# Eight more places for raw weights, lent by later stages through one table, and the first two blocks of x taken in halves

**Profiler page.** One profiled execution on the slowest core, in us unless ns is written; L12 is line 12 of the kernel. 1 busy time (PEld: TensorE's weight loads), 2 busy tenths in 40 slices (PEclk: granted clock), 3 DMA queues, 4 the chain that ended last, 5 costly groups with the idle time before them and its releaser, 6 DMA issues.

```text
span 354.1 us, 4402 instructions; the slowest of 8 cores (349.7 to 354.1 us)
## 1 busy us (share of the span) xinstructions
PE 342.0 (97%) x1612; PEld 274.1 (77%) x1612; DVE 279.0 (79%) x333; ACT 246.2 (70%) x332; POOL 1.0 (0%) x7
## 2 busy tenths in 40 slices
PE   6899999999899999999999999999999999999896
PEld 6688778888788888888887677787878888887663
DVE  1899489877986565457589966989999998889873
ACT  3994659757964364533959688777889888777770
POOL 0000000000000000000000000000000000000000
PEclk9699999999999999999999999999999999999999
DMA  7998334350687855644558999999999999999941
GB/s 185 321 288 232 111 118 122 118 162 15 194 231 235 244 166 169 174 132 120 180 159 269 306 330 341 328 327 308 338 336 317 331 334 313 347 317 340 311 169 59
DMA packets 23637, 83.21 MB, mean 235 GB/s; under 512 B 2752, under 2 KB 3136, under 8 KB 23616
## 3 DMA queue, kind: packets, MB, share of 16 engines
q1 hardware_dynamic: 22752, 81.47, 73.0%
q10 hardware_dynamic: 864, 1.46, 1.5%
HBM read 82.40 MB, written 0.52 MB: 234 GB/s over the span
## 4 chain that ended last, share of the span: by engine, by line
PE 75%; DVE 14%; DMA 7%; issue 2%; ACT 1%; DVEq 0%; SPq 0%; ACTq 0%
PE ps L972 22%; PE ps L974 21%; PE ps L973 21%; DVE w_lo L699 9%; DMA w_raw<-wt 5%; DMA wa_raw<-wga 2%; PE ps L1001 1%; PE ps L1002 1%; PE ps L1239 1%; PE ps L1229 1%; PE ps L1262 1%; PE ps L1210 1%; PE ps L1207 1%; PE ps L1063 1%; DVE t_e L772 1%
## 5 line engine op out<-in xcount | busy, mean ns | idle before, releaser
L699 DVE TENSOR_TENSOR w_lo<-w_raw,w_hi 128x1024 fp32r<-128x1024 f32 (+1 forms) x79 | 92.6, 1205 | 10.6 <-ACT w_hi L475 10.4
L475 ACT ACTIVATE w_hi<-w_raw 128x1024 fp32r<-128x1024 f32 (+1 forms) x79 | 80.3, 1043 | 21.2 <-PE ps L974 17.7
L475 ACT ACTIVATE w_hi<-w_more 128x1024 fp32r<-128x1024 f32 x35 | 36.7, 1060 | 9.0 <-DMA w_more<-wt 5.4
L699 DVE TENSOR_TENSOR w_lo<-w_gt,w_hi 128x1024 fp32r<-128x1024 f32 x34 | 40.4, 1219 | 3.1 <-ACT w_hi L475 3.0
L699 DVE TENSOR_TENSOR w_lo<-w_more,w_hi 128x1024 fp32r<-128x1024 f32 x35 | 41.0, 1218 | 0.6 <-ACT w_hi L475 0.4
L475 ACT ACTIVATE w_hi<-w_gt 128x1024 fp32r<-128x1024 f32 x34 | 35.9, 1061 | 7.8 <-PE ps L974 4.7
L972 PE MATMUL ps<-w_hi,xo_hi 128*128 128x512 f32 x96 | 38.8, 404 | 0.0
L973 PE MATMUL ps<-w_lo,xo_hi 128*128 128x512 f32 x96 | 37.6, 392 | 0.0
L974 PE MATMUL ps<-w_hi,xo_lo 128*128 128x512 f32 x96 | 37.6, 391 | 0.0
L972 PE MATMUL ps<-w_hi,act_u_hi 128*128 128x512 f32 x64 | 25.9, 405 | 2.4 <-DVE w_lo L699 2.2
L972 PE MATMUL ps<-w_hi,act_h_hi 128*128 128x512 f32 x64 | 25.9, 405 | 0.4 <-DVE act_h_lo L942 0.4
(11 more groups left out here) (210 smaller groups left out, 664.0 us busy)
## 6 DMA issues: line engine op xcount, KB each, us to landing
w_raw<-wt SPq DMA_DIRECT2D x71, 512.0 KB, 6.0
w_more<-wt SPq DMA_DIRECT2D x35, 512.0 KB, 19.2
w_gt<-wt SPq DMA_DIRECT2D x34, 512.0 KB, 18.6
w_raw<-xt SPq DMA_DIRECT2D x8, 512.0 KB, 7.4
w_raw<-xh SPq DMA_DIRECT2D x8, 448.0 KB, 5.5
x_res<-x_own ACTq DMA_DIRECT2D x1, 512.0 KB, 8.5
wa_raw<-wa ACTq DMA_DIRECT2D x1, 256.0 KB, 4.9
const<-consts ACTq DMA_DIRECT2D x1, 256.0 KB, 5.8
```

The costliest lines, as they stand in the source:

```text
L475: a.activation(w_hi[:, m % SLOTS, 0:size], raw_piece(n, size), ACT.Copy).then_inc(hi_done, 1)
L699: v.tensor_tensor(w_lo[:, s, 0:size], raw_piece(w_at(m), size), w_hi[:, s, 0:size].bitcast(F32), ALU.subtract).then_inc(lo_done, 1)
```

**Timings so far.**

- median of 3 runs: 356.85 us (356.81 to 357.01)
- profiled execution, by the clock of the runs: 355.9 us
- its span, slowest core (3): 354.1 us; all cores 349.7 to 354.1
- PE busy: 342.0 us (97%)
- DVE (VectorE) / ACT (ScalarE) busy: 279.0 (79%) / 246.2 (70%)
- load queue: 81.5 MB, 73% of 16 DMA engines' span
- granted PE clock, mean of core 3: 0.990

**Task.**

```python
hn = rmsnorm(h, norm_mix[l])
proj = hn @ w_in[l]
(gq, gk, gv, gg, ga, sq, sk, sv, gate_a, gate_b) = jnp.split(proj, split_at, axis=-1)
y_gla = gla_branch(gq, gk, gv, gg, ga, w_alpha2[l], b_alpha[l], gla_norm[l]) @ w_branch_gla[l]
y_swa = swa_branch(sq, sk, sv, swa_q_norm[l], swa_k_norm[l], swa_sinks[l]) @ w_branch_swa[l]
merged = jax.nn.sigmoid(gate_a) * y_gla + jax.nn.sigmoid(gate_b) * y_swa
h = h + (merged @ w_out[l]).astype(h.dtype)
hm = rmsnorm(h, norm_mlp[l])
u = jnp.square(jax.nn.relu(hm @ w_up[l]))
h = h + (u @ w_down[l]).astype(h.dtype)
```

**Modification.**

1. **Places by a table.** LIVES gives each group of raw places its tile, its count and the first and last n that may use it; for each n the free place that has been out of use longest is taken. New are three places in w_gates (in x's low half, beyond what the G steps hold; later the space of silu, gate_a and o_tok), usable once K 3 is done and up to the GG 1 step's first piece; and, once G 7 is done, one for good (w_more 11, "tail"), two in the space of probT up to GA 0's second half, and two in that of act_o up to BS 0's second half; act_o's two come back when BG is done. w_more grows from 9 to 12 places. o_tok and gate_b swap their space. There are 26 places in the last stages, not 23.
2. **Waits for it.** SyncE waits for K 3 and for G 7 before the first use of the new groups, and for BG 1 before act_o's. ScalarE waits before its work in GG 0, PT 0 and OT for the low half of the last piece in the borrowed space (`emptied`).
3. **The start.** The key weights w0 come second in the queue, before x1, and in halves: columns 0 to 511 (the blocks k = 0 to 3) before x1, the rest before x2. xg_hi and xg_lo of x0 and x1, and w0's high and low halves, are made in halves of 512 columns. low_rank does the matmuls with xg_hi first, then those with xg_lo, each waiting only for its half; `first_block(k)` does block k of K 0 for k = 0, 1 right after low_rank(k), first what needs only w0's high half. Squares of x0 and x2 move one block later on ScalarE, and neg_sink moves behind on VectorE.
4. **KT 3.** SQ 1 is cut after one piece and not after two, so KT 3 comes one piece earlier; VectorE prepares one piece less ahead of it.

```diff
-         ("EX", 3), ("SQ", 0, 2, 4), ("SQ", 1, 0, 2), ("KT", 3), ("SQ", 1, 2, 4), ("QN", 0),
+         ("EX", 3), ("SQ", 0, 2, 4), ("SQ", 1, 0, 1), ("KT", 3), ("SQ", 1, 1, 4), ("QN", 0),
...
+def after(step):
+
+    return KB + FIRST[step] + takes(step) + AHEAD
...
-NEW_SLOTS = {KB + FIRST[("GA", 0, 0, 2)] + 3: ("gt", RAWS_GT), KB + FIRST[("BS", 0, 0, 2)] + 4: ("state", RAWS_STATE),
-             KB + FIRST[("BS", 0, 2, 4)] + 10: ("prob", RAWS_PROB), KB + FIRST[("BS", 0, 2, 4)] + 14: ("probT", RAWS_PROBT)}
...
+LIVES = {"raw": ("w_raw", 0, RAWS, 0, KB + PIECES),
+           "gates": ("w_gates", 0, 3, after(("K", 3)), KB + FIRST[("GG", 1, 0, 4)]),
+           "tail": ("w_more", 11, 1, after(("G", 7)), KB + PIECES),
+           "probT0": ("w_more", 7, 2, after(("G", 7)), KB + FIRST[("GA", 0, 2, 4)]),
+           "act_o0": ("w_more", 9, 2, after(("G", 7)), KB + FIRST[("BS", 0, 2, 4)]),
+           "gt": ("w_gt", 0, RAWS_GT, after(("V", 1, 2, 4)), KB + PIECES),
+           "state": ("w_more", 0, 3, after(("OG", 0)), KB + PIECES),
+           "prob": ("w_more", 3, 4, after(("PT", 3)), KB + PIECES),
+           "probT": ("w_more", 7, 2, after(("PV", 1)), KB + PIECES),
+           "act_o": ("w_more", 9, 2, after(("BG", 1, 2, 4)), KB + PIECES)}
...
+    _s = min((i for i in range(len(HOMES)) if _n <= HOMES[i][4]), key=lambda i: _free[i])
     SLOT.append(_s)
-    _last[_s] = _n
+    _free[_s] = _n + 1
...
-    if step in (("BG", 1, 0, 2), ("MT", 0), ("MT", 1), ("O", 1, 1, 2), ("HT", 0)):
+    if step in (("SQ", 1, 0, 1), ("BG", 1, 0, 2), ("MT", 0), ("MT", 1), ("O", 1, 1, 2), ("HT", 0)):
         return AHEAD - 1
...
+        def emptied(eng, name):
+
+            eng.wait_ge(lo_done, last_in(name) + 1)
...
                 if n == 1:
                     sp.dma_start(wa_raw[:], wga).then_inc(wga_in, 16)
+                    sp.dma_start(raw_piece(n)[:, 0:HALF], wt[0][:, 0:HALF]).then_inc(w0_in, 16)
+                    weights_at = 1
+                    continue
+                if n == 3:
+                    sp.dma_start(raw_piece(1)[:, HALF:], wt[0][:, HALF:]).then_inc(raw_in[raw_slot(1)], 16)
...
+                if before is None and home == "gates":
+                    sp.wait_ge(piece_done, end_of(("K", 3)))
+                elif before is None and home in ("tail", "probT0", "act_o0"):
+                    sp.wait_ge(piece_done, end_of(("G", 7)))
...
-            squares_after = {0: (0,), 1: (1,), 2: (2,), 4: (3,), 5: (4,)}
+            squares_after = {1: (1,), 3: (2,), 4: (3,), 5: (4,)}
             for k in range(KB):
-                if k == X_BEFORE:
-                    high(0)
+                if k == 1:
+                    act.wait_ge(w0_in, 16)
+                    a.activation(w_hi[:, 0, 0:HALF], raw_piece(w_at(0))[:, 0:HALF], ACT.Copy).then_inc(w0_hi, 1)
+                    square(0)
+                if k == 2:
+                    wait_raw(act, w_at(0))
+                    a.activation(w_hi[:, 0, HALF:], raw_piece(w_at(0))[:, HALF:], ACT.Copy).then_inc(hi_done, 1)
...
+                for part, (done, half) in enumerate(((x_hi, x_hi_half), (x_lo, x_lo_half))):
+                    for g in range(2):
+                        c = slice(g * HALF, (g + 1) * HALF)
+                        pe.wait_ge(half if k < HALVED and g == 0 else done, k + 1)
+                        ins = t_.matmul(ps[:, g, :], cut, xg[part][:, k, c], start=k == 0 and part == 0,
+                                        stop=k == KB - 1 and part == 1)
...
+            def first_block(k):
+
+                w = weights(0, k, P)
+                o = [ps[:, k_banks(0) + g, :] for g in range(2)]
+                x = [[xg[part][:, k, g * HALF:(g + 1) * HALF] for g in range(2)] for part in range(2)]
+                pe.wait_ge(w0_hi, 1)
+                for g in range(2):
+                    t_.matmul(o[g], w[0], x[0][g], start=k == 0, stop=False)
+                for g in range(2):
+                    t_.matmul(o[g], w[0], x[1][g], start=False, stop=False)
+                pe.wait_ge(w0_lo, 1)
+                for g in range(2):
+                    t_.matmul(o[g], w[1], x[0][g], start=False, stop=False)
...
-            for k in range(X_BEFORE, KB):
-                low_rank(k)
-                if k < K_WITH_LOW:
+            for k in range(KB):
+                low_rank(k)
+                if k < HALVED:
+                    first_block(k)
+                elif k < K_WITH_LOW:
+                    wait_lo(pe, 0)
                     for g in range(2):
                         k_block(0, g, k)
```

More of the change, by code:

```diff
@@ L109 @@
 RAWS = 6
[L110 removed]
+RAWS_GT, RAWS_MORE = 8, 12
 SLOTS = 5
@@ L128 @@
 STEP_OF = [step for step in STEPS for _ in range(takes(step))]
-X_BEFORE = 2
+def after(step):
+    return KB + FIRST[step] + takes(step) + AHEAD
+X_BEFORE = 1
+HALVED = 2
 def x_at(k):
@@ L249, in program @@
             gate_a = sb("gate_a", [P, D_MODEL], F32, region)
+            o_tok = sb("o_tok", [P, GLA_HEADS, DV], F32, region)
             gate_b = sb("gate_b", [P, D_MODEL], F32, region)
-            o_tok = sb("o_tok", [P, GLA_HEADS, DV], F32, region)
+        with ExitStack() as region:
+            sb("hold_gates", [P, 2 * KB * GLA_HEADS * DK + KB * P + 2 * 2 * P + 2 * KB * P], F32, region)
+            w_gates = sb("w_gates", [P, 3, PIECE], F32, region)
         with ExitStack() as region:
@@ L307, in program @@
             sb("hold_ac4", [P, a_floats + c_floats], F32, region)
-            w_more = sb("w_more", [P, RAWS_STATE + RAWS_PROB + RAWS_PROBT, PIECE], F32, region)
+            w_more = sb("w_more", [P, RAWS_MORE, PIECE], F32, region)
         ps = ctx.enter_context(nc.psum_tensor("ps", [P, 8, HALF], F32))
@@ L360, in raw_piece @@
         def raw_piece(n, size=PIECE):
[L361 to L365, removed]
+            tile, i = HOMES[raw_slot(n)][1:3]
+            return {"w_raw": w_raw, "w_gates": w_gates, "w_more": w_more, "w_gt": w_gt}[tile][:, i, 0:size]
+        def emptied(eng, name):
+            eng.wait_ge(lo_done, last_in(name) + 1)
         def wait_raw(eng, n):
@@ L433, in _ @@
                 before = raw_before(n)
-                fresh = NEW_SLOTS[n][0] if n in NEW_SLOTS else None
-                if fresh == "gt":
+                home = HOMES[raw_slot(n)][0]
+                if before is None and home == "gates":
+                    sp.wait_ge(piece_done, end_of(("K", 3)))
+                elif before is None and home in ("tail", "probT0", "act_o0"):
+                    sp.wait_ge(piece_done, end_of(("G", 7)))
+                elif before is None and home == "gt":
                     sp.wait_ge(piece_done, end_of(("V", 1, 2, 4)))
-                elif fresh == "state":
+                elif before is None and home == "state":
                     sp.wait_ge(og_pe, 2)
-                elif fresh == "prob":
+                elif before is None and home == "prob":
                     sp.wait_ge(pt_pe, 2 * KV_HEADS)
-                elif fresh == "probT":
+                elif before is None and home == "probT":
                     sp.wait_ge(pv_pe, 2)
+                elif before is None and home == "act_o":
+                    sp.wait_ge(piece_done, end_of(("BG", 1, 2, 4)))
                 elif before is None:
@@ L645, in _ @@
                         act.wait_ge(pv_pe, 1)
+                    if i == 0:
+                        emptied(act, "probT0")
                     for kt in range(2):
```

56 lines of the change are left out of this document (33 added, 23 removed).

**Outcome.** Change in run time: -2.2%.

| | before | after |
|---|---|---|
| median | 356.89 us (4 runs) | 349.12 us (4 runs, 348.49 to 349.29) |
| ratio, 95% interval | | 0.978 (0.976 to 0.980) |
| profiled execution: by the clock of the runs, span | 355.9, 354.1 us | 349.02, 347.2 us |
| spans of the eight cores | 349.7 to 354.1 us | 345.5 to 347.2 us |

The change takes away 7.8 us. By the profiled executions, the mean of the eight spans fell by 5.8 us (352.2 to 346.4). Another 1.1 is that the slowest core lies nearer to that mean (1.9 above it before, 0.8 after), and 0.9 that the profiled execution lay 0.95 under the median before and 0.1 after.

A forecast was written before the change was run, and what follows sets the result against it. PE was taken as the bound, busy 342.0 of 354.1 us, so only its standing or half-clock time could be won. Core 5, then slowest: 353.0 - 2.7 - 0.9 - 1.8 = 347.6, 6.5 below 354.1; 356.85 - 6.5 = 350.3 us, range 349.0 to 353.2.

The forecast's parts named there:

- The end: Last stages: transfers let go earlier by more places, so waits for late landings vanish; 3.7 us on core 3, bounds 1.9 to 3.7.
- n = 77: Mid-queue transfer taking w54's place: tightest return of a place, free at 197.8, due to land at 202; it just holds.
- The new waits: SyncE's waits for K 3 and G 7, ScalarE's before silu, probT copy and act_o: said to cost nothing.
- KT 3: Gap before G 0: one piece sooner, kend's low half is ready earlier; gain 0.9 us, bounds 0 and 1.07.
- The start: Up to S, when K 0's second stretch (blocks 5 to 7) begins: reordering gains 2.3 us on core 3, 1.8 on core 5.
- (a): Start: the clock comes back earlier or is not lost, so x's arrival bounds every core; S 25.1 to 25.9, 349.3 us; 15%.
- The floor under S: Start of K 0's second stretch: x's arrival (last xg_lo 24.23, low rank 0.9) holds it to at least 25.1, gain at most 3.1.
- (d): K 0 and K 1: PE waits before each low rank and stays at half clock; slower, 358.8 us if until 35; 4%.
- The last step of the sum: Whole run: 6.5 us between slowest cores carried over as a difference from the median, 356.85 - 6.5 = 350.3 us.
- (b): Start gives nothing: halves cost what they bring, or half clock lasts longer; 352.3, up to 353.2 us; 15%.
- (e): Whole kernel: the change does nothing, as places are not the limit and transfers only run slower later; 356.8 us; 3%.
- (c): Mid-kernel: the queue runs dry at n = 77 to 89 and half the end's loss stays; 352.1 us; 9%.

The follow-up runs named there:

- places_undone: Changed kernel with the table of places, waits and spaces of the kernel before; start and KT 3 as changed: 349.95 us a core, run 353.22 us.
- kt3_only: Kernel before with only KT 3 moved one piece sooner: 348.62 us a core against 349.74, run 352.08 us against 353.75.
- early: Changed kernel plus squares 3, 4 and one sum moved behind x7, and high-half matmuls first in blocks 2 to 4: 345.32 us a core, run 348.00 us.
- start_only: Kernel before with only the new start (queue order, halves, first_block): 347.85 us a core against 349.74.
- warm20: Changed kernel with the old start and 20 warm-up matmuls instead of 14: 347.76 us a core, run 351.71 us.
- changed_again: The changed kernel itself, run again on the third chip: 346.57 us a core, run 350.25 us.
- late_pe: Changed kernel with low_rank(0) and low_rank(1) waiting for the whole of xg_lo before their first matmul: 346.26 us a core, run 349.04 us.
- whole: Changed kernel without the halves: w0 still second in the queue but in one piece: 346.21 us a core, run 349.06 us.
- places_only: Kernel before with only the new places, their waits and the o_tok/gate_b swap: 349.32 us a core against 349.74, run 352.89 us against 353.75.
- start_undone: Changed kernel with the old start and 14 warm-up matmuls, places and KT 3 as changed: 348.45 us a core, run 351.21 us.
- three_places: Changed kernel with only the three places in w_gates, without the five that open after G 7: 346.20 us a core.

**Why the prediction was right, and where it was not.**

**The end: right, the term 0.3 too large.** 3.7 were predicted on core 3, 3.4 came (83.72 to 80.35 from UT to the last matmul). Half of the excess is a misread row: 350.74 in the chain of rows 5 for the last matmul, where the timeline of the kernel before has 350.57; the rest is 11.1 expected for the last stretch, where a clean one takes 11.21. The last piece landed at 330.3 on core 3, predicted near 332; n = 77 made nobody wait. places_undone, which loses all of it, shows that it is the places. The mechanism was told too simply: not only pieces sent in advance but also SyncE free in time for w_gt. And the size holds for chips like this one and the third: on the first the places were worth 0.4 us.

**The new waits: right, nothing.** SyncE's order, emptied and the swap cost nothing: G 0 to UT takes 170.29 after 170.35.

**KT 3: right**, 0.9 predicted, 0.9 on every core, by itself in kt3_only too.

**The start: the step that failed.** "At the clock that core 3 has now" was carried through the walk, S = 26.0 on core 3 and 26.3 on core 5. Measured 25.15 and 24.24. The clock is not lost at all. That was rival (a), with 15%, and it is what happened; 349.12 lies outside the 349.7 to 351.3 that had 54%. The 349.3 that stood beside (a) came close by luck. With (a)'s own S of 25.9 on core 5 the prediction's sum gives 324.9 + 25.9 - 2.7 - 0.9 = 347.2 and 349.9 us; 349.3 asks for an S of 25.2 on both cores.

The floor under S was misread too. S was held to be at least 25.1, by x's arrival, but five of the eight cores have less, down to 23.99. On core 5 x7 landed at 20.4 before and at 20.5 after, while the last xg_lo ended at 25.04 before and at 23.61 after. What lies between is ScalarE's and VectorE's work from x2's landing on, and x2 landed at 13.5 before and 12.2 after. early, which takes squares out of this stretch (and lets PE work further ahead), gains 0.9 us more.

The prediction took the gain for ten matmuls in an earlier place. How the 1.9 us really divide between this order and the clock is argued, not shown. For the clock: in the kernel before on the first chip, cores that kept it take 347.5, start_only 347.85. In warm20 the cores with the clock take 346.8, 0.3 to 0.8 more than those of changed_again (346.5), late_pe and whole (346.0 both), which would leave the order at most that. But such cores chose themselves: of the eight in places_only two kept the clock, with S at 24.28 and 25.03, and on them x1 had landed at 7.3 and 7.6 us, on five of the other six at 8.4 or later. And warm20 as a whole takes 347.76, only 0.7 less than start_undone on another chip, with 43 in 100 more cores at full clock. So the order may be worth more than 0.8.

The reason against (d), that PE stays without holes, was the right one; it should have been followed to its end, which is that the clock doesn't fall in the first place. The rule of the Trainium skill cited for (a) ("TensorE: Matmul & The Clock Gate", "HAM oscillation") agrees with these runs in its direction: 198 of 206 cores keep 2.4 GHz with the changed start, 24 of 316 with the old one. The hole alone does not tell which core loses its clock, as core 4 of late_pe shows. The estimate from "DMA: Bandwidth & Descriptors" in the Trainium skill, by which a start split into halves would give only 0.3, does not agree: start_only gives 1.9, and whole, without halves, is no faster. The 2 us of that page are a fit to transfers issued from GpSimd, and these are issued from SyncE.

**The last step of the sum: the larger miss.** 350.3 was 356.85 less 6.5 between slowest cores. The cores gave 6.9 (354.1 to 347.2), 0.4 more, by the start; and the profiled execution's 0.95 us below the median was carried over as if the new kernel would have it too. After, it is 0.1 from profile to median. 0.4 + 0.85 is the 1.2 that was missed. The 0.95 was most likely the kernel before's scatter: on the third chip ten of its executions lie between 355.6 and 357.9 us.

**Rivals (b) to (e)** did not come. Of (c), the dry queue, there is no trace: no w_hi waits for a landing after 36 us on any core of the nine profiled kernels with eight places.

**What to carry to other kernels.**

Before asking what order of matmuls is fastest at the start, see whether a wait lets TensorE's clock fall; in the kernel before such waits showed as part of the spread between cores (349.7 to 354.1, then 345.5 to 347.2). More buffers pay only where transfers would end after compute, and where both end nearly together the chip decides: a kernel without the new places lost 0.7 us at the end on one and 3.1 on another, so try such a change on more than one. When several terms each cut the slowest core, add them on the mean core too, and ask whether the distance from profile to median is scatter that the change takes away before it is carried over.

**What was not expected of the hardware.**

- Three chips, one kernel: 353.75, 353.77 and 356.5 us, and a piece of 512 KB takes 1.60 to 1.62 us in the last 80 transfers of kt3_only on the first and 1.62 to 1.65 in those of places_undone on the third.
- Whether the clock falls in the start is a matter of chance with odds: kept on 9 of 126, 11 of 104 and 4 of 86 cores with the kernel before, 33 of 76 with six more warm-up matmuls, 198 of 206 with the changed start (start_only, three_places, changed_again, places_undone and the first comparison). Cores that lost it took 1.5 us longer, or 3 where it stayed low longer (kernel before, first chip: 347.5 us at a mean clock of 1.00, 349.0 at 0.995, 350.6 at 0.99).
- A pause of 4 to 5 us between the landings of x3 and x4 on one core of eight, the others without it, once each in the profiled executions of start_only, changed_again and places_undone. It is not bound to x4: three_places has 4.6 us between x6 and x7 on one core, late_pe 4.3 between x5 and x6. No run tells what it is.
